# Residual squares and their sum placed one weight block later, behind the next low half

**Profile.** The page is one execution under the profiler, slowest core; times in us unless marked ns, Lnnn a source line. Parts: engine busy times, 40 slices in busy tenths (PEclk is TensorE's granted clock), DMA queues, the critical chain, the costliest instruction groups (busy, mean ns, idle before and its releaser), DMA issues.

```text
span 2905.8 us, 57236 instructions
## 1 busy us (share of the span) xinstructions
PE 2878.6 (99%) x24662; PEld 2801.4 (96%) x24662; DVE 1565.2 (54%) x1679; ACT 1117.1 (38%) x1121; POOL 107.0 (4%) x144
## 2 busy tenths in 40 slices
PE   9999999999999999999999999999999999999998
PEld 9999999999999998898999999999999999999998
DVE  6444444444567576676755655465544444444444
ACT  5333333333334353544534644333433333333333
POOL 0000000000000002011020010000000000000000
PEclk9999999999999999999999999999999999999999
DMA  5444454444556452735436544555444445444444
GB/s 209 159 166 157 160 174 167 167 165 151 165 178 232 173 191 100 255 119 208 160 121 253 173 148 161 190 200 187 164 161 162 161 160 168 174 161 171 151 160 142
DMA packets 85460, 495.80 MB, mean 171 GB/s; under 512 B 10320, under 2 KB 10496, under 8 KB 44096
## 3 DMA queue, kind: packets, MB, share of 16 engines
q1 hardware_dynamic: 71424, 444.14, 43.4%
q0 software_dynamic: 9280, 32.72, 3.2%
q10 hardware_dynamic: 4608, 16.78, 1.4%
HBM read 462.80 MB, written 30.80 MB: 170 GB/s over the span
## 4 chain that ended last, share of the span: by engine, by line
PE 93%; DVE 3%; DMA 2%; ACT 2%; issue 1%; SPq 0%; DVEq 0%; ACTq 0%; POOLq 0%
PE psum L528 29%; PE psum L529 28%; PE psum L530 28%; PE psum L876 1%; DMA out_ret_s<-sb_s_ret 1%; DVE sb_w_lo L1489 1%; PE psum L692 1%; PE psum L649 0%; DMA sb_raw<-in_gu 0%; DVE sb_w_lo L1495 0%; ACT sb_w_hi L1077 0%; PE psum L889 0%; PE psum L886 0%; PE psum L947 0%; DMA sb_s_ret<-in_s_ret 0%
## 5 line engine op out<-in xcount | busy, mean ns | idle before, releaser
L528 PE MATMUL psum<-sb_h_hi,sb_w_hi 128*128 128x288 f32 x4384 | 1314.7, 300 | 4.0 <-DVE sb_w_lo L1489 2.5
L530 PE MATMUL psum<-sb_h_hi,sb_w_lo 128*128 128x288 f32 x4384 | 1295.7, 296 | 0.0
L529 PE MATMUL psum<-sb_h_lo,sb_w_hi 128*128 128x288 f32 x4384 | 1294.9, 295 | 0.0
L1495 DVE TENSOR_TENSOR sb_w_lo<-sb_raw,sb_w_hi 128x2048 fp32r<-128x2048 f32 (+1 forms) x348 | 712.5, 2047 | 723.5 <-ACT sb_w_hi L1068 720.4
L1068 ACT ACTIVATE sb_w_hi<-sb_raw 128x2048 fp32r<-128x2048 f32 (+1 forms) x349 | 600.3, 1720 | 1245.8 <-PE psum L530 1217.1
L528 PEld LDWEIGHTS psum<-sb_h_hi,sb_w_hi 128*128 128x128 f32 x4384 | 825.0, 188 | 29.6 <-issue 20.4
L529 PEld LDWEIGHTS psum<-sb_h_lo,sb_w_hi 128*128 128x128 f32 x4384 | 825.5, 188 | 1.3 <-issue 1.0
L530 PEld LDWEIGHTS psum<-sb_h_hi,sb_w_lo 128*128 128x128 f32 x4384 | 825.4, 188 | 0.0
L529 PE MATMUL psum<-sb_g_lo,sb_w_hi 128*128 128x288 f32 x1408 | 416.7, 296 | 0.0
L528 PE MATMUL psum<-sb_g_hi,sb_w_hi 128*128 128x288 f32 x1408 | 415.6, 295 | 0.4
L530 PE MATMUL psum<-sb_g_hi,sb_w_lo 128*128 128x288 f32 x1408 | 414.6, 294 | 0.0
(11 more groups left out here) (380 smaller groups left out, 2395.1 us busy)
## 6 DMA issues: line engine op xcount, KB each, us to landing
sb_raw<-in_gu SPq DMA_DIRECT2D x175, 1024.0 KB, 4.8
sb_raw<-in_down SPq DMA_DIRECT2D x128, 704.0 KB, 4.1
sb_raw<-in_w_mix SPq DMA_DIRECT2D x72, 1024.0 KB, 4.9
sb_raw<-in_w_gates SPq DMA_DIRECT2D x32, 1024.0 KB, 5.4
sb_s_ret<-in_s_ret POOLq DMA_DIRECT2D x32, 512.0 KB, 8.0
out_ret_s<-sb_s_ret ACTq DMA_DIRECT2D x32, 512.0 KB, 5.0
sb_raw<-in_w_ro SPq DMA_DIRECT2D x16, 1024.0 KB, 4.8
sb_raw<-in_w_out SPq DMA_DIRECT2D x16, 1024.0 KB, 4.9
```

Of the source, the lines that this page charges most:

```text
L528: pe.matmul(out, wh, xh, start=start, stop=False)
L529: pe.matmul(out, wh, xl, start=False, stop=False)
L530: return pe.matmul(out, wl, xh, start=False, stop=stop)
L1495: dve.tensor_tensor(w_lo[:, slot, 0:cols], raw[:, slot, 0:cols], w_hi[:, slot, 0:cols].bitcast(F32), ALU.subtract).then_inc(lo_made, 2)
```

**Timings so far.**

- time, median of 3 runs: 2904.41 us (2902.89 to 2906.91)
- profiled execution: 2907.57 us, its span 2905.8 us
- PE (TensorE matmul) busy: 2878.6 us, 99%
- DVE (VectorE) busy: 1565.2 us, 54%
- ACT (ScalarE) busy: 1117.1 us, 38%
- mean granted TensorE clock: 0.995
- chain that ended last: PE 93%, DVE 3%, DMA 2%, ACT 2%, issue 1%

**Task.**

```python
def rms_norm(x, g):
    xf = x.astype(jnp.float32)
    y = xf * lax.rsqrt(jnp.mean(xf * xf, axis=-1, keepdims=True) + NORM_EPS)
    return (y * g.astype(jnp.float32)).astype(x.dtype)

def swiglu(x, w_gu, w_down):
    gate, up = jnp.split(x @ w_gu, 2, axis=-1)
    return (jax.nn.silu(gate) * up) @ w_down

def decoder_layer(x, pos, ret_S0, rwkv_S0, shift0, p):
    x = x + 0.5 * swiglu(rms_norm(x, p['norm_ffn1']), p['ffn1_w_gu'], p['ffn1_w_down'])
    h = rms_norm(x, p['norm_mix'])
    z = h @ p['w_in']
    ...
    x = x + merged @ p['w_out']
    x = x + 0.5 * swiglu(rms_norm(x, p['norm_ffn2']), p['ffn2_w_gu'], p['ffn2_w_down'])
    return x, ret_S, rwkv_S, shift
```

**Change tried.** In `take`, the squares and their sum leave the place right after the residual's addition and become a function of their own, `take_squares`. It is called behind the low half of the next weight block. For r = 3 the signal `x_made`, on which ScalarE's in-place gain waits, moves with it; for r = 1 and 2 the signal stays in `take`. After the last pair of a projection `take_squares` directly follows `take`, as before.

```diff
@@ -1613,7 +1613,11 @@
                         return
                     if r < 3:
                         dve.sem_inc(x_made, 1)
-                    squared(pr)
+
+                def take_squares(i, j):
+                    if r is None:
+                        return
+                    squared(bass.ds(i * 4 + 2 * j, 2))
                     if r == 3:
                         dve.sem_inc(x_made, 1)
                     if (i, j) == (times - 1, 1):
@@ -1636,10 +1640,12 @@
                         if j == 0 and not is_first(i):
                             take(i - 1, 1)
                         if j == 1 and not is_first(i):
+                            take_squares(i - 1, 1)
                             low_of(2 * i - 1)
                         if j == per // 2:
                             take(i, 0)
                         if j == per // 2 + 1:
+                            take_squares(i, 0)
                             low_of(2 * i)
                 if r is None:
                     ch.loop(times, body, 2)
@@ -1650,6 +1656,7 @@
                 if following is not None:
                     split(0, following)
                 take(times - 1, 1)
+                take_squares(times - 1, 1)
                 if r is not None and r < 3:
                     split(0, following + 1)
                     low_of(2 * times - 1)
```

**After the run.** The kernel needs nearly the same time, 0.19% less.

| | before | after |
|---|---|---|
| time, median of 20 runs each | 2905.26 us | 2899.73 us |
| ratio, after to before | | 0.9981, 95% interval 0.9975 to 0.9987 |
| profiled execution, its span | 2907.57 us, 2905.8 us | 2899.28 us, 2897.5 us |
| PE busy | 2878.6 us | 2872.2 us |
| DVE busy | 1565.2 us | 1564.1 us |

The kernel after is 0.19% faster, 5.5 us (by the interval, 3.8 to 7.3 us). One execution of the kernel before, at 4592.96 us, is left out of the ratio. No engine has less to do, so the time comes out of order and waiting alone.

The account below looks back on a forecast made before the run. The prediction took TensorE as the bound, running almost without a gap where the change acts. Removing 14 x 0.28 = 3.9 us of stalls gave 2904.4 - 3.9 = 2900.5 us, range 2898.3 to 2904.0.

Parts of the forecast that it names:

- a block whose low half stood behind the squares: Last down projection: ScalarE's high-half starts stand 4.65 us apart over such a block instead of 4.37, 0.28 us lost.
- fourteen stalls of 0.28 us: Two down projections with squares, seven reordered pairs each: the 0.28 us lost per pair goes, 3.9 us won.
- 1.5 us between the end of its low half and the block end: Output projection: low half ends at 2025.18, block end 2026.69; 1.5 us spare, so nothing is gained.
- The late in-place gain: Last projection: ScalarE's gain waits for the squares, ends 0.5 us past the next high half's start; absorbed, some 0.3 us left.
- The feared way to slower: Last projection: whole gain pair, 0.97 us, before each high half, unabsorbed: 6.8 us lost against 3.9 won, 2907.3 us; slower 0.05.

**Why the forecast of about 4 us held, and where it fell short.**

**What bounds the time.** The forecast read from ScalarE's starts that a block whose low half stood behind the squares took 4.65 us instead of 4.37, although TensorE's matmul row had no gap. That was right. The main cause of the measured gain is this: with the squares ahead of it, VectorE finished the next block's low half 0.29 us too late for TensorE, seven times in each of the two down projections that end in a norm. The weight loads waited 1.8 and 1.9 us there before and had no such wait after. Moved in the first of the two alone, the step fell from 17.74 to 17.53 us there and the other kept its 17.74 to 17.80 us; moved in the last alone, the last had 17.45 and the first kept 17.74 to 17.77. With the squares computed twice ahead of the low half the steps rose to 18.57 and 18.54 us and the kernel's time by 12 us, so VectorE's time ahead of the low half counts in full.

**The size.** The forecast was fourteen stalls of 0.28 us, 3.9 us; the kernel gained 5.5, and 3.9 lies near the lower end of its interval. In the profiled executions the first down projection fell by 1.67 us and the last by 2.25, together 3.9. The agreement is partly luck. The last stall of each stage was larger (17.90 and 17.87 us instead of 17.74), and in the first one some 0.5 us came back because TensorE ran at 17.53 us per pair and not at 17.45, a pace that also appears in stages that the change does not touch. At one pace the stalls are worth 2.2 us each (124.4 to 122.2), 4.4 in all.

**The whole kernel.** The measured difference is 5.5 us, by its interval 3.8 to 7.3. Moved in one place at a time, the ratios were 0.9990 (first down projection), 0.9996 (last) and 0.9997 (output projection), together 0.0017 or 4.9 us, each uncertain by 0.0009; of the three only the first is clear of noise by the whole times. At equal granted clock, by a line through the executions of each job, the three gave 2.4, 2.4 and 0.2 us, each within about 1.2; this estimate fits the stages. The 1.1 us between 4.4 and 5.5 is inside the interval and was traced to nothing; whether it exists is open. The two traces differ by more, 8.3 us. The 3 us of it in the long middle stretch need nothing from the change: with the first projection's order as before, that stretch took 1094.0 us in one kernel, against 1100.9 before and 1097.7 after, at a granted clock of 1.00 against 0.99 in both of these. An effect of a microsecond or so there is not excluded.

**The output projection gives nothing.** The forecast found 1.5 us between the end of its low half and the block end, took them all as spare, and forecast no gain. There was none to be seen: moved there alone, the ratio was 0.9997 (0.9988 to 1.0006) and no weight load waited, and even with the squares computed twice ahead of the low half its steps stayed at 12.69 us. But the spare time is less than the 1.5 us. In the last down projection before the low half ended at 2788.73 with the block's end seen at 2788.89, and TensorE had already lost 0.29, so the low half is wanted about 0.45 us ahead of that mark (0.29 + 0.16) and the room was some 1.1 us.

**The late in-place gain is absorbed.** The forecast had the gain in the last down projection start 3.9 us after the high half and push the next one by 0.5 us, with 0.3 us left. Measured: 3.88, 0.39 and 0.40 us. The room was measured by computing the squares twice behind the low half. The gain then came 0.79 us later, each step grew by 0.39, and the stage took 124.84 us, 0.4 more than in the original order. The feared way to slower, every gain in front of a high half with nothing to absorb it, is thus real in kind: in the kernel after it was 0.4 us away. Its feared price of 6.8 us was seen nowhere; the 0.79 us of delay cost 2.7.

**Nothing more to be had there.** With the squares and their sum left out, but for the last pair's squares, the two down projections took 122.69 and 122.17 us, as in the kernel after, and the kernel 2900.85 us, ratio 0.9987 (0.9978 to 0.9996), no less than with them moved.

**What to carry to other kernels.**

When TensorE's matmul row is full, look for short stalls in the spacing of what its blocks release and in the waits of the weight loads, and compare a stage with its twin that lacks the suspected work (122.2 against 124.4 us here). Work of a helper engine that nobody waits for belongs behind the operand that TensorE waits for next; it is worth its lateness times its count, not its duration (0.29 us of 1.5 here). Before moving it, follow every signal that goes with it: the in-place gain waited for the squares, and its 0.4 us of room decided whether this stage won 2.2 us or lost 0.4.

**What the runs showed of the hardware.**

- In this kernel TensorE needs the next block's low half about 0.45 us ahead of the moment at which ScalarE is seen to start on the last block's release. Three cases agree: low half ended 0.16 us ahead of that start and 0.29 us were lost (kernel before); 0.06 ahead and 0.39 lost (squares twice behind); 0.65 behind and 1.09 lost (squares twice ahead, 5.46 us per block against 4.37). With 0.57 us ahead, in the output projection with the squares twice, nothing was lost.
- Same matmuls, two paces: 12.69 or 12.75 us per pair of the output projection and 17.45 or 17.53 us per pair of a down projection, 0.4% apart, steady inside a stage and changing between stages and executions, with a granted clock of 1.00 in the rows of both. What sets it was not found.
- The scatter of whole runs goes with the mean granted clock. Of 55 executions of the kernel before, the three at 0.998 took 2898.9 to 2901.4 us and the four at 0.994 took 2907.6 to 2911.1 us. That is more than the effect of this change, which the stage lengths of one trace show better than a few times do.
- A semaphore increment that stands as an instruction of its own between two chained VectorE operations costs 0.11 us. The squares began 1.00 us after the addition with two increments between (r = 1 and 2) and 0.90 with one (r = 3); the sum began 0.79 us after the squares with none and 0.91 with one, for operations of 0.76 us. With the increment on the instruction itself, increment and wait together add 0.03 us to the 0.76. The Trainium skill, VectorE: DVE Perf Modes, "The DRAIN you can't avoid", reports that eight copies took as long with a semaphore after each as with one after the last. No run here has the increment without the wait; an operation that waited for nothing started 0.07 us before the end of the one ahead (squares at 2781.57, low half's end at 2781.64).
